# Four score buffers in the attention, one pair of units in other PSUM banks, and a split first norm

**Trace summary.** The page is one execution under the profiler, slowest core; times in us unless marked ns, Lnnn a source line. Parts: engine busy times, 40 slices in busy tenths (PEclk is TensorE's granted clock), DMA queues, the critical chain, the costliest instruction groups (busy, mean ns, idle before and its releaser), DMA issues. The chain is left out here.

```text
span 1702.2 us, 22695 instructions
## 1 busy us (share of the span) xinstructions
PE 1535.5 (90%) x8553; PEld 969.5 (57%) x8553; DVE 748.0 (44%) x1557; ACT 445.2 (26%) x889; POOL 229.2 (13%) x430
## 2 busy tenths in 40 slices
PE   5999999968889999999589999987788999999994
PEld 2555565558875574545355556645777557445543
DVE  4179633656763250111345983265576325011116
ACT  2311323342321122122141122333422211212212
POOL 0211200024530030000220000002453003000002
PEclk9899999968899999999799999996789999999995
DMA  9469974833134269999441205293223403999964
GB/s 330 137 207 287 256 226 171 310 95 47 29 76 138 100 223 346 374 363 371 156 167 50 99 25 161 68 335 88 45 37 77 139 1 134 380 379 360 370 240 185
DMA packets 122831, 322.63 MB, mean 190 GB/s; under 512 B 19204, under 2 KB 40006, under 8 KB 108918
## 3 DMA queue, kind: packets, MB, share of 16 engines
q1 hardware_dynamic: 90096, 249.19, 43.0%
q0 software_dynamic: 12928, 49.29, 9.2%
q10 hardware_dynamic: 19718, 22.92, 3.9%
HBM read 254.51 MB, written 62.91 MB: 186 GB/s over the span
## 5 line engine op out<-in xcount | busy, mean ns | idle before, releaser
L841 PE MATMUL ps<-hreg,ring 128*128 128x512 f32 x768 | 396.5, 598 | 5.6 <-ACT hreg L1472 5.6
L842 PEld LDWEIGHTS ps<-hreg,ring 128*128 128x128 f32 x768 | 146.7, 191 | 184.9 <-issue 184.9
L1305 PE MATMUL ps<-ring,tok 128*128 128x512 f32 x544 | 236.7, 593 | 4.3 <-ACT tok L1824 4.1
L1305 PEld LDWEIGHTS ps<-ring,tok 128*128 128x128 f32 x544 | 103.2, 190 | 134.6 <-issue 128.6
L842 PE MATMUL ps<-hreg,ring 128*128 128x128 f32 x768 | 148.2, 275 | 0.0
L1320 PE MATMUL ps<-ring,work 128*128 128x512 f32 x272 | 122.4, 593 | 0.0
L841 PEld LDWEIGHTS ps<-hreg,ring 128*128 128x128 f32 x768 | 117.4, 193 | 7.5 <-issue 7.4
L2420 DVE TENSOR_TENSOR work<-work,ps 128x256 f32<-128x256 f32 x34 | 14.3, 421 | 240.4 <-ACT work L1808 240.4
L1968 DVE SCALAR_TENSOR_TENSOR mixA<-cin_reg,small,mixA 128x655 f32<-128x655 f32 x120 | 106.9, 893 | 0.0
L2424 DVE COPY zs<-ps 128x1024 f32<-128x1024 f32 x34 | 41.6, 1224 | 120.0 <-PE ps L1320 120.0
L1982 DVE SCALAR_TENSOR_TENSOR tmp_reg<-mixb_reg,small,tmp_reg 128x642 f32<-128x642 f32 x96 | 84.5, 880 | 0.0
(11 more groups left out here) (395 smaller groups left out, 2507.7 us busy)
## 6 DMA issues: line engine op xcount, KB each, us to landing
ring<-in_w SPq DMA_DIRECT2D x102, 1024.0 KB, 9.2
ring<-in_w_mod SPq DMA_DIRECT2D x23, 2048.0 KB, 10.9
ring<-in_w_in SPq DMA_DIRECT2D x12, 2048.0 KB, 13.3
tok<-xs SPq DMA_DIRECT2D x34, 512.0 KB, 10.7
ys<-zs ACTq DMA_DIRECT2D x34, 512.0 KB, 7.7
xs<-zero POOLq DMA_DIRECT2D x8, 1792.0 KB, 19.7
ys<-zero POOLq DMA_DIRECT2D x8, 1664.0 KB, 18.4
ring<-diag_own SPq DMA_DIRECT2D x80, 128.0 KB, 4.8
```

The costliest lines, as they stand in the source:

```text
L841: mm(o[:, 0:TS], lhs(k), rhs(k)[:, 0:TS], start=k == 0, stop=k == nk - 1)
L842: ins = mm(o[:, TS:T], lhs(k), rhs(k)[:, TS:T], start=k == 0, stop=k == nk - 1)
L1305: ins = mm(bank(2 + q), xgT[q][:, k, :], w, start=k == 0, stop=k == KD - 1)
```

**Timings so far.**

| | before |
|---|---|
| median of 3 runs | 1706.54 us (1701.64 to 1710.03) |
| the profiled execution's own time | 1704.02 us |
| its span | 1702.2 us |
| TensorE busy | 1535.5 us (90%) |
| VectorE busy | 748.0 us (44%) |
| ScalarE busy | 445.2 us (26%) |
| GpSimd busy | 229.2 us (13%) |
| mean granted TensorE clock | 0.936 |

**Reference program.**

```
for l in range(2):
    h  = rmsnorm(x) * g1 * (1 + scale1) + shift1        # first norm, modulated
    p  = h @ w_in                                       # conv, attention and delta-rule inputs
    na = softmax(q k^T / 8 + rel_bias | q k_ctx^T / 8) [v | v_ctx]   # 4 heads, neighbourhood + 128 cached keys
    x  = x + gate1 * (concat(conv(p), na, delta_rule(p)) @ w_out)
    m  = rmsnorm(x) * g2 * (1 + scale2) + shift2
    x  = x + gate2 * sum over the two chosen experts of weight_e * expert_e(m)
y = rmsnorm(x) * g_final
```

**Change tried.** The attention's scores get four SBUF buffers in place of two, and the per-unit statistics four columns. The seventh pair (units 12 and 13) uses PSUM banks 1 and 3, and the delta rule's `gram_kq` moves from unit 8 to unit 6 (its masks on VectorE from units 9 and 10 to 7 and 8). The value products of a pair run one unit later in the order, ahead of the next even unit's turn. In the combine, ScalarE does the scaling by the first expert's weight; the squares go to another buffer. The first norm of the second layer is split: root, norm and modulation for the sample tokens, then for the context, and the first projection product does all of the sample's columns before the context's, with the last chunk's sums inside it. One table load is left out, and the first weight load of the second layer waits for four gathers in place of five.

```diff
+        def score_bank(i):
+            return bank(2 * (i % 2) + (1 if 12 <= i < 14 else 0))
-        sc = [tok_flat[:, at_ + 512 * i:at_ + 512 * (i + 1)] for i in range(2)]
+        sc = [tok_flat[:, at_ + 512 * i:at_ + 512 * (i + 1)] for i in range(2)] + [hreg[:, a:a + 512] for a in (1024, 2048)]
...
# SyncE
-                if l:
-                    for y in yg_loaded:
-                        sp.wait_ge(y.sem, y.at(l, 0))
                 for c_ in range(7):
+                    if l and c_ == 0:
+                        for y in yg_loaded[:NCH - 1]:
+                            sp.wait_ge(y.sem, y.at(l, 0))
+                    if l and c_ == 1:
+                        sp.wait_ge(yg_loaded[NCH - 1].sem, yg_loaded[NCH - 1].at(l, 0))
...
# TensorE
+            def chunk_sums(c_, layer):
+                pe.wait_ge(sq_ready.sem, sq_ready.at(layer, c_ + 1 if c_ + 1 < NCH else KD))
+                for k in range(KD):
+                    ins = mm(ps[:, 2048 + P * c_:2048 + P * (c_ + 1)], ones, yg[1][c_][:, P * k:P * (k + 1)],
+                             start=k == 0, stop=k == KD - 1)
+                if c_ >= NCH - 2:
+                    ins.then_inc(norm_ss.sem, 1)
+                def first_gemm(wt):
+                    o = gslot(0)
+                    need(gemm_out[0], 0)
+                    for k in range(KD):
+                        need(h_sample, k + 1)
+                        mm(o[:, 0:TS], wt[:, k, 0:P], hT[:, k, 0:TS], start=k == 0, stop=k == KD - 1)
+                        if k == 1:
+                            chunk_sums(NCH - 1, l)
+                    for k in range(KD):
+                        need(h_ready, k + 1)
+                        ins = mm(o[:, TS:T], wt[:, k, 0:P], hT[:, k, TS:T], start=k == 0, stop=k == KD - 1)
+                    ins.then_inc(gemm_done.sem, 1)
                 def score_pair(i):
-                    need(gemm_out[0], gg // 2)
-                    need(gemm_out[1], gg // 2)
+                    if i == 12:
+                        need(dn_mat, 4)
+                    else:
+                        need(gemm_out[0], gg // 2 - (1 if i == 14 else 0))
+                        need(gemm_out[1], gg // 2 - (1 if i == 14 else 0))
...
-                    if i == 8:
+                    if i == 6:
                         for d in range(2):
                             gram_kq(0, d)
...
+                    if i >= 2 and i % 2 == 0:
+                        values(i // 2 - 1)
...
-                    if i >= 16 or i % 2:
-                        values(i // 2 if i < 16 else i - 8)
+                    if i >= 16:
+                        values(i - 8)
...
# ScalarE
+                    else:
+                        roots_of(0, TS, 2048, 1)
+                        need(mod_ready, 1)
+                        for k in range(KD):
+                            need(norm_x, k + 1)
+                            modulate(k, 0, TS, 0).then_inc(h_sample.sem, 1)
+                            if k == 3:
+                                roots_of(TS, T, 2048, 2)
+                        for k in range(KD):
+                            need(norm_x, KD + k + 1)
+                            modulate(k, TS, T, 1).then_inc(h_ready.sem, 1)
...
+                def scale_first(c_):
+                    need(yg_loaded[c_], 32)
+                    A_(yg[0][c_], yg[0][c_], ACT.Copy, scale=w1_[:, c_:c_ + 1]).then_inc(comb_scaled.sem, 1)
+                scale_first(0)
+                scale_first(1)
+                for c_ in range(NCH):
+                    if c_ + 2 < NCH:
+                        scale_first(c_ + 2)
+                    if l + 1 < L:
                         need(comb_added, c_ + 1)
-                        A_(yg[0][c_].rearrange("p (k n) -> p k n", k=KD), xT[:, :, tokens(c_)], ACT.Square)\
+                        A_(yg[1][c_].rearrange("p (k n) -> p k n", k=KD), xT[:, :, tokens(c_)], ACT.Square)\
...
# VectorE
                 def att_scores(i):
-                    if i >= 2:
-                        need(att_pt, i - 1)
-                    o, s = gslot(gg % 2), sc[i % 2]
+                    if i >= 4:
+                        need(att_pt, i - 3)
+                    o, s = score_bank(i) if i < 16 else gslot(gg % 2), sc[i % 4]
...
-                    if i in (9, 10):
-                        query_mats(0, i - 9)
+                    if i in (7, 8):
+                        query_mats(0, i - 7)
...
                 def weigh(c_):
-                    need(yg_loaded[c_], 32)
-                    step(V.tensor_scalar(yg[0][c_], yg[0][c_], w1_[:, c_:c_ + 1], None, ALU.mult))
+                    need(comb_scaled, c_ + 1)
                     V.scalar_tensor_tensor(yg[0][c_], yg[1][c_], w2_[:, c_:c_ + 1], yg[0][c_], ALU.mult, ALU.add)\
```

More of the change, by code:

```diff
@@ L77 @@
 PRM_DMAS = 17
-ACT_STEPS, DVE_STEPS, POOL_STEPS = 12, 222, 5 * 30
+ACT_STEPS, DVE_STEPS, POOL_STEPS = 11, 217, 5 * 30
 R_BMOD, R_G1, R_G2, R_CW, R_CB = 0, 48, 56, 64, 126
@@ L218, in build @@
         work = sb("work", [P, 6 * T])
-        small = sb("small", [P, 1110 + 400])
+        small = sb("small", [P, 1114 + 400])
         rst = sb("rst", [P, T])[:, :]
@@ L253, in build @@
         wab = carve(KD * 32).rearrange("p (k n) -> p k n", k=KD)
-        st = carve(16)
+        st = carve(20)
         rt = small[:, at[0]:at[0] + 400]
@@ L420, in build @@
         sq_ready = signal("sq_ready", 2 * KD)
-        norm_ss = signal("norm_ss", 2)
-        norm_r = signal("norm_r", 2)
-        norm_x = signal("norm_x", KD)
+        norm_ss = signal("norm_ss", 3)
+        norm_r = signal("norm_r", 5)
+        norm_x = signal("norm_x", 2 * KD)
         sq_added = signal("sq_added", 6)
@@ L525, in build @@
         yg_loaded = [signal(f"yg_loaded{c_}", 32) for c_ in range(NCH)]
+        comb_scaled = signal("comb_scaled", NCH)
         comb_done = signal("comb_done", NCH)
+        h_sample = signal("h_sample", KD)
         comb_turned = signal("comb_turned", NCH)
@@ L817, in norm_sums @@
                     mm(ps[:, 0:TS], ones, hT[:, 0, 0:TS], start=True, stop=True)
-                    mm(ps[:, TS:T], ones, hT[:, 0, TS:T], start=True, stop=True).then_inc(norm_ss.sem, 1)
+                    mm(ps[:, TS:T], ones, hT[:, 0, TS:T], start=True, stop=True).then_inc(norm_ss.sem, 2)
                 if l == 0:
@@ L853, in score_pair @@
                     for x in range(2):
-                        mm(gslot(x)[:, 0:n], qa[x], qkT[rs[x], 2 + h // 2, P * KB0[t]:P * KB0[t] + n], start=True, stop=True)
+                        mm(score_bank(i + x)[:, 0:n], qa[x], qkT[rs[x], 2 + h // 2, P * KB0[t]:P * KB0[t] + n], start=True, stop=True)
                     for x in range(2):
-                        mm(gslot(x)[:, n:n + P], qa[x], kcT[rs[x], P * (h // 2):P * (h // 2 + 1)], start=True, stop=True)\
+                        mm(score_bank(i + x)[:, n:n + P], qa[x], kcT[rs[x], P * (h // 2):P * (h // 2 + 1)], start=True, stop=True)\
                             .then_inc(gemm_done.sem, 1)
@@ L929, in _ @@
                             ins.then_inc(kc_turned.sem, 1)
+                        if l and g == 0:
+                            first_gemm(wt)
+                            g += 1
+                            continue
                         gemm(g, lambda k: wt[:, k, m * P:(m + 1) * P], lambda k: hT[:, k, :],
@@ L958, in turn_probs @@
                     for j in range(KBN[i // 4] + 1 if i < 16 else 2):
-                        ins = turn(ps[:, 2048 + P * j:2048 + P * (j + 1)], sc[i % 2][:, P * j:P * (j + 1)], ident)
+                        ins = turn(ps[:, 2048 + P * j:2048 + P * (j + 1)], sc[i % 4][:, P * j:P * (j + 1)], ident)
                     ins.then_inc(att_pt.sem, 1)
@@ L1362, in next_sums @@
                 def next_sums(c_):
[L1364 to L1369, removed]
+                    if c_ + 1 < NCH:
+                        chunk_sums(c_, l + 1)
                 def last_turn(c_):
@@ L1385, in _ @@
                     for k in range(KD):
-                        o = 1024 * (c_ % 2) + P * k
+                        o = 1024 * ((c_ + 1) % 2) + P * k
                         ins = turn(ps[:, o:o + P], yg[0][c_][:, P * k:P * (k + 1)], ident)
@@ L1463, in first_norm, with roots_of, modulate @@
                         A_(hT[:, k, :], xT[:, k, :], ACT.Square).then_inc(sq_ready.sem, 1)
[L1464 to L1473, removed]
+                    def roots_of(a, b, lo, done):
+                        need(norm_ss, done)
+                        A_(rst[:, a:b], ps[:, lo + a:lo + b], ACT.Ln, scale=1.0 / D, bias=eps_c)\
+                            .then_inc(norm_r.sem, 3 if b - a == T else 1)
+                        need(norm_r, 2 * done - 1)
+                        A_(rst[:, a:b], rst[:, a:b], ACT.Exp, scale=-0.5).then_inc(norm_r.sem, 1)
+                    def modulate(k, a, b, i):
+                        return A_(hT[:, k, a:b], hT[:, k, a:b], ACT.Identity, scale=A[0][:, k, i:i + 1], bias=mod[:, k, i:i + 1])
+                    if l == 0:
```

(75 more changed lines are left out.)

**Estimate beforehand.** The prediction took the engine-to-engine loop in the attention's later half as the bound. Attention 13 plus boundary 3 minus last stage 1 gave 15 us, 1706.5 to 1691.5 us, range 1684 to 1701.

**After the run.** Change in run time: -1.4%.

| | before | after |
|---|---|---|
| median | 1705.62 us (1701.64 to 1710.03, 4 runs) | 1680.69 us (1674.15 to 1685.31, 4 runs) |
| after / before | | 0.9861, 95% interval 0.9842 to 0.9880 |
| span of the profiled execution | 1702.2 us | 1677.7 us |
| TensorE busy | 1535.5 us | 1527.7 us |
| VectorE busy | 748.0 us | 738.7 us |

A forecast was written before the change was run, and what follows sets the result against it.

The forecast's parts named there:

- What bounded it: Attention: TensorE and DMA full beside the modulation weights, at most 1 us there; later the loop between engines sets the pace.
- The size of the attention: Attention of both layers: 1.5 to 2 us off each of four pairs, 6 to 7 us a layer, 13 for two.
- The layer boundary: Second layer's start: first projection product about 5 us sooner; the context's part follows at ScalarE's pace, leaving 3 us.
- The last stage: Kernel's end: ScalarE scales all five chunks before its first root, VectorE's final norm may wait; 1 us charged.
- The counter-case: Attention gives nothing: low clock, values hold up turns; late roots cost 4 us, hand-overs 1 to 2; 1709 us, slower 0.05.

**Why the direction was right and the size was not.**

The forecast was 1691.5 us, in a range of 1684 to 1701; the kernel takes 1680.69. The main cause of the gain lies in the attention's second half, after the modulation products: four score buffers and the later value products cut the loop between the engines, and TensorE, which waits less, keeps its full clock there in the second layer. The traces show this half 7.92 us shorter in the first layer and 14.47 in the second.

**What bounded it: right.** The prediction said that in the modulation half TensorE and the DMA are full and at most a microsecond is to be had, and that later a loop from engine to engine sets the pace. The first half was 2 us shorter in each layer, but it streams from memory and in the first layer took 54.8 to 61.3 us over the runs of the other kernels, so no gain can be claimed there. In the second half of the second layer TensorE was busy 3 to 4.5 of 6 us and VectorE mostly under 3; after the change VectorE was busy 5.4 and 5.6, and TensorE did 51 matmul records in a window where it had done 18 to 30.

**The size of the attention: the step that failed.** The prediction took 1.5 to 2 us off each of four pairs, 6 to 7 us a layer, 13 in all; the two second halves lost 22.4. The first layer, 7.92 us, came near; the miss is in the second, where a pair went from 8.19 us to 3.87, that is 4.3 off. The term was sized with TensorE at its low level, 1.2 GHz, roughly 6 us of work a pair, and the full clock only as a bonus. But the low clock belonged to the waits of the loop: before, it fell to 0.50 behind two waits of 0.7 us at the end of the modulation products, stayed at 0.50 to 0.78 over 6 us windows with waits of 0.6 to 2.2 us, and then TensorE's own work was up to 1.8 times as long in the same loop (a score product 1.23 us in place of 0.70). That this is a cause and not a companion was shown by a kernel that takes no wait away and only puts useless products into TensorE's waits: the clock stayed at 1.00 and 13 us were gained. The Trainium skill, "TensorE: Matmul & The Clock Gate", section "What's actually happening", says that the gate sets the clock by how busy the engine has been lately; the windows agree, 0.50 with bare waits and 1.00 with useless products in them. With the clock full and the loop whole, the second half of the second layer took 24.87 us, fillers included; with the loop cut as well 16.40. So both halves of the cause are real, about 6 and 8.5 us there taken in this order, of 30.87 before. In the first layer the clock after the change still fell (0.72 in two of three windows of 6 us), and its gain is the smaller one.

**Which edit does it.** No one edit. With everything but the two more score buffers the time was 1700.27 us; with these buffers alone 1697.95; with everything but the new place of the value products 1692.32. Alone, the buffers only move VectorE's wait: it then waits up to 3.7 us for score products that stand behind the values in TensorE's order, and TensorE stays at the low clock. The banks of the seventh pair with the earlier key-query products, which the prediction counted as part of the gain, are worth little: without them 1682.74 us, an interval that overlaps the whole change's.

**The layer boundary: wrong, and hidden by the larger error.** The prediction expected the first projection product about 5 us sooner and 3 us left after it. It began 2.8 us sooner, counted from the first gather, but the product behind it began 0.9 us later than before. The prediction looked for what is lost in ScalarE's pace on the context's part. ScalarE does wait there, 3.47 us for the last chunk's sums before the context's root, but no wait of TensorE stands between the two products. What the prediction left out is TensorE's own time: the sums now run inside the first product (2.77 us, where they had taken 2.05 ahead of it), and its first part had a granted clock of 0.68. The clock makes this comparison partly a matter of luck. With the boundary unchanged, the second product began 44.7 and 45.1 us behind the first gather in the two profiles whose first product had the full clock, and 47.5 and 47.7 in the two where it began at 0.50; with the boundary changed it began 45.8 to 46.1 us behind, at 0.68 in all four profiles. So the change lost about one microsecond against the one case and gained about one and a half against the other. With the attention's part alone the kernel took 1679.46 us, so the boundary, the combine and the last stage together are worth about nothing; half a per cent either way is not excluded.

**The last stage: right.** One microsecond was charged because ScalarE scales all chunks before its first root. The trace shows 1.06 us, with VectorE's first final norm 4.07 us in that wait; over the profiles of the kernels with and without it the stage differs by 0.3 to 1.2 us, so that the close match is partly luck.

The counter-case, value products holding up the turns and TensorE staying at the low clock, did not come. Not settled is how much of the value order's 12 us is the order and how much the clock that it keeps up, since the kernel with the old order had the low clock too. Nor is it settled which of the waits the clock fell by, as the useless products shortened several at once.

**What to carry to other kernels.**

Where several engines hand one small piece of work around, look at the clock column before sizing a wait: waits on TensorE are paid twice if the clock falls behind them, as it did here behind waits of 0.7 us, and filling them with anything, even useless products, tells in one run how much of the loop is clock. More buffers help only as far as the next instruction in each engine's fixed order; move that too, or the wait only changes its name. A product that is split to start early gains little if work that used to stand ahead of it moves inside it and if its first part runs at the low clock.

**What was not expected of the hardware.**

A high busy share of TensorE can belong to a starved engine. Two windows of the second layer, before and with four buffers alone:

```profile
1155.00:1161.00 6.00, 5.20 (x31) 4.11 (x32) 3.31 (x8) 1.91 (x6) 0.76 (x3) 0.50 0.99 182
```

```profile
1160.80:1166.80 6.00, 4.18 (x30) 3.18 (x26) 3.67 (x12) 2.38 (x6) 4.22 (x11) 0.50 0.95 332
```

TensorE is busy 5.20 and 4.18 of 6 us, with 31 and 30 matmuls at a clock of 0.50. After the change it did 51 in 4.29 us at 1.00. By the busy column alone the first of these windows looks as full as the fullest one after the change (5.22 us, also 51 records). The waits ahead of it and in it were short, 0.7 to 0.8 us, so that it is easily passed over in a list of long waits.
